# The norm gain of the first layer: into the frames, or into the weights

## The chip, the cores and the metric

One NeuronCore of a Trainium2 chip runs the whole program. Its engines are TensorE (PE, matmuls; its weight loads are listed as PEld), VectorE (DVE), ScalarE (ACT), GpSimd (POOL) and SyncE (SP, which here only issues DMAs). Each engine works through its own queue in order, and the queues meet only at semaphores. The metric is the time of one execution on the device, in microseconds.

## The reference, cut to what matters

One step of a two-layer encoder over 1024 prompt frames and 64 sample frames of width 1024. The change touches only the first lines of layer 0:

```python
def _rmsnorm(x, g):
    y = xf * lax.rsqrt(jnp.mean(xf * xf, axis=-1, keepdims=True) + EPS) * g
def _gdn_layer(x, norm_g, w_in, w_conv, ...):
    h = _rmsnorm(x, norm_g)
    proj = h @ w_in                      # 1024 -> 4096 q/k/v + 2048 z + 16 b + 16 a
    qkv, z, b, a = jnp.split(proj, ...)
    conv = silu(causal 4-tap convolution of qkv over time)
    q = _l2norm(q) * DK ** -0.5
    k = _l2norm(k)
```

The gain g multiplies the columns of x, and those are the rows of w_in. So (x·r·g) @ w_in is the same as (x·r) @ (g·w_in), with r the inverse root of a frame: the gain may be put on the frames or on the weights. Behind this follow a gated delta rule, a dense feed-forward, a second layer with attention and eight experts, and a last norm; they fill the time from about 750 us on and are the same in both kernels.

## The kernel before, in words

Frames come in 9 tiles of 128 rows (the last has 64). The work is a row of stages, each with a barrier of all engines ahead of it. Nothing is scheduled by a planner: each engine's order is the order of the code, and each wait is written by hand. Three stages matter.

**load** (line 222). For every tile t: SP loads the frames into `xin` (four buffers). ACT squares and sums them (`length`, line 308) and takes the root; DVE inverts it (line 340) and writes `xn` = frames × inverse root × gain in one instruction (line 344). PE turns the frames (`px`, line 264) and the normed frames (`ph`, line 274) to get channels on the partitions. Of the turned frames ACT copies one half to `xT` (line 315), DVE the other (line 350). Of the turned normed frames ACT writes the rounded part of `hT` (line 321) and DVE the remainder (line 357). Every fp32 product of this kernel is three fast ones: high × high, high × low, low × high (`split_product`, lines 210 to 212).

**gates** (line 376) multiplies `hT` with the last 32 columns of w_in, `wba`.

**project** (line 501) multiplies `hT` with the other 6144 columns, in 48 tiles of 128. Tile n = 2·i + u has buffers u = 0 or 1 of everything. Tiles 0 to 15 are q and k, 16 to 31 are v, 32 to 47 are z. The way of a tile of weights: ACT issues its load (`load_next`, line 712) at the start of the treatment of the tile two before it; ACT rounds it to `w_hi` (line 722); POOL subtracts to get `w_lo` (line 696); PE runs 72 matmuls on it (`product`). The way of a product: ACT copies it from PSUM to `xpad` (lines 729 to 731); POOL has put the three history columns and the taps `cw` there (`history`, lines 688 and 689) and saves the tail (691, 692); DVE runs the four taps (`conv`, lines 818 and 821), for which it waits on `hist_set` and `emptied`; ACT takes the silu (737) and issues the next load; SP stores it. For q and k tiles there is more: ACT squares (742), PE sums the squares with a matrix of ones in three blocks (`norms`, line 639), ACT takes Ln of each block (749) and one Exp (751), DVE scales (830). The third block uses the PSUM bank of the first, so it waits for the first Ln. The norms of tile n−1 are placed thus: blocks 0 and 1 after the product of tile n, block 2 inside the product of tile n+1, ahead of its k = 3.

In ACT's order the treatment of a q/k tile n is: issue the load of tile n+2, copy product n, round the weights of tile n+2, three Ln and an Exp for tile n−1, silu n, square n.

Of the kernel before, what the change touches and what calls it, by code (L numbers as in the profile page):

```python
# [11 lines left out]
ACT = mybir.ActivationFunctionType  # L12
# [209 lines left out]
def load_stage(nc, m, io, hT):  # L222
# [4 lines left out]
    with Stage(nc, "load") as st:  # L227
        rows = st.sb("rows", [N_GAINS, P])
        crow = st.sb("crow", [P, P])
        hrow = st.sb("hrow", [HIST * 32, P])  # L230
        xin, xn, gain = st.sb("xin", [P, XIN, D]), st.sb("xn", [P, 2, D]), st.sb("gain", [P, D])
        sq = st.sb("sq", [P, D])
# [4 lines left out]
        xl = [st.sem(f"frames_loaded{i}") for i in range(XIN)]  # L237
        squared, rooted, inverted, normed, x_turned, h_turned, h_rounded, h_split = (st.sem(n) for n in (
            "squared", "rooted", "inverted", "normed", "x_turned", "h_turned", "h_rounded", "h_split"))
        x_copied, gain_l = [st.sem(f"x_copied{h}") for h in range(2)], st.sem("gain_loaded")  # L240
        tiles_x = [io["x_prompt"][0, s:s + n, :] if s < PROMPT else io["x_sample"][0, :, :] for s, n in TILES]
        with st.block() as block:
            @block.sync
            def _(sp):
                sp.dma_start(m["const"][:, :], io["consts"][:, 0:CONST_W]).then_inc(const_l, 16)
                for t, (s, n) in enumerate(TILES):
# [4 lines left out]
                    sp.dma_start(xin[0:n, t % XIN, :], tiles_x[t]).then_inc(xl[t % XIN], 16)  # L251

            @block.tensor
            def _(pe):
                ident = m["const"][:, 0:P]

                def frames(t):
                    s, n = TILES[t]
                    pe.wait_ge(xl[t % XIN], PRE + 16 * (t // XIN + 1))
                    for h in range(2):  # L260
                        if t >= 1:
                            pe.wait_ge(x_copied[h], PRE + t)
                        for k in range(4):
                            last = pe.transpose(px[:, h, k * P:k * P + n], xin[0:n, t % XIN, (4 * h + k) * P:(4 * h + k + 1) * P], ident[0:n, 0:n])
                        last.then_inc(x_turned, 1)

                def unit(t):
                    s, n = TILES[t]
                    pe.wait_ge(normed, PRE + t + 1)
                    for h in range(2):  # L270
                        if t >= 2:
                            pe.wait_ge(h_split, PRE + 2 * (t - 2) + h + 1)
                        for k in range(4):
                            last = pe.transpose(ph[:, t % 2, h, k * P:k * P + n], xn[0:n, t % 2, (4 * h + k) * P:(4 * h + k + 1) * P], ident[0:n, 0:n])
                        last.then_inc(h_turned, 1)

                pe.wait_ge(const_l, PRE + 16)
                frames(0)
                frames(1)
                pe.wait_ge(small, PRE + 16 * 11)  # L280
                pe.transpose(pg[:, 0:N_GAINS], rows[:, :], ident[0:N_GAINS, 0:N_GAINS])
                pe.transpose(pg[:, 64:64 + P], crow[:, :], ident)
                pe.transpose(pg[:, 192:192 + HIST * 32], hrow[:, :], ident[0:96, 0:96]).then_inc(gturn, 1)
                for t in range(NT):
                    unit(t)
                    if t + 2 < NT:
                        frames(t + 2)

            @block.scalar
            def _(act):  # L290
                act.dma_start(gain[:, :], io["norm_attn"][0:1, :].broadcast_to([P, D])).then_inc(gain_l, 16)
                for at, name in ((G_ATTN0, "norm_attn"), (G_FFN0, "norm_ffn")):
                    act.dma_start(rows[at:at + 16, :], io[name].rearrange("l (k p) -> (l k) p", p=P)).then_inc(small, 16)
                for at, name in ((G_KV, "kv_norm"), (G_FINAL, "final_norm")):
                    act.dma_start(rows[at:at + 8, :], io[name].rearrange("(k p) -> k p", p=P)).then_inc(small, 16)
                act.dma_start(rows[G_ONORM:G_ONORM + 1, :], io["gdn_o_norm"]).then_inc(small, 16)
# [14 lines left out]

                def frames(t):
                    s, n = TILES[t]
                    act.wait_ge(x_turned, PRE + 2 * t + 1)
                    act.activation(m["xT"][:, 0:4, s:s + n], px[:, 0, :].rearrange("p (k c) -> p k c", c=P)[:, :, 0:n], ACT.Copy).then_inc(x_copied[0], 1)

                def rounding(t):
# [5 lines left out]
                act.wait_ge(eps_set, PRE + 1)  # L323
                for t in range(2):
                    length(t)
                    frames(t)
                for t in range(NT):
                    if t + 2 < NT:
                        length(t + 2)
                    rounding(t)  # L330
                    if t + 2 < NT:
                        frames(t + 2)
                act.wait_ge(small, PRE + 16 * 11)

            @block.vector
            def _(dve):
                def norm(t):
                    n = TILES[t][1]
                    dve.wait_ge(rooted, PRE + t + 1)
                    dve.reciprocal(rinv[0:n, t:t + 1], root[0:n, t:t + 1]).then_inc(inverted, 1)  # L340
                    dve.wait_ge(inverted, PRE + t + 1)
                    if t >= 2:
                        dve.wait_ge(h_turned, PRE + 2 * (t - 1))
                    dve.scalar_tensor_tensor(out=xn[0:n, t % 2, :], in0=xin[0:n, t % XIN, :], scalar=rinv[0:n, t:t + 1], in1=gain[0:n, :],
                                             op0=ALU.mult, op1=ALU.mult).then_inc(normed, 1)

                def frames(t):
                    s, n = TILES[t]
                    dve.wait_ge(x_turned, PRE + 2 * t + 2)
                    dve.tensor_copy(m["xT"][:, 4:8, s:s + n], px[:, 1, :].rearrange("p (k c) -> p k c", c=P)[:, :, 0:n]).then_inc(x_copied[1], 1)  # L350

# [7 lines left out]
                dve.memset(m["eps"][:, :], EPS).then_inc(eps_set, 1)  # L359
                dve.wait_ge(gain_l, PRE + 16)  # L360
                for t in range(2):
                    norm(t)
                    frames(t)
# [4 lines left out]
                for t in range(NT):  # L368
                    if t + 2 < NT:
                        norm(t + 2)  # L370
                    remainder(t)
                    if t + 2 < NT:
                        frames(t + 2)


def gates_stage(nc, m, hT, io):

    with Stage(nc, "gates") as st:
# [16 lines left out]
        with st.block() as block:  # L395
# [56 lines left out]
            def _(dve):  # L452
                v = Chain(dve, dv)
                w = Chain(dve, own)
                w(dve.memset(ba[:, :, :, :], 0.0))
                dve.wait_ge(w_loaded, PRE + 16)
                split_weights(dve, wba[:, :, :], wba_hi[:, :, :], wba_lo[:, :, :], w_rounded, w_split, 0)
                dve.wait_ge(summed, PRE + 1)
# [42 lines left out]
def project_stage(nc, m, hT, io):  # L501
# [5 lines left out]
    with Stage(nc, "proj") as st:  # L507
# [16 lines left out]
            "w_loaded", "tile_summed", "tile_emptied", "convolved", "silued", "tails_kept", "hist_set", "squared", "inverted", "united", "stored"))  # L524
        w_rounded, w_split = two("w_rounded"), two("w_split")
        zeroed, nsummed, rooted, own = (st.sem(n) for n in ("pad_zeroed", "norms_summed", "rooted", "vector_step"))
# [12 lines left out]
        with st.block() as block:  # L539
# [82 lines left out]
            def _(pe):  # L622
                def product(i, u, norms_of=None):
                    pe.wait_ge(w_split[u], PRE + i + 1)
                    pe.wait_ge(emptied[u], PRE + i)
                    for k in range(KD):
                        if k == 3 and norms_of is not None:
                            norms(*norms_of, (2,))
                        for b, (c, n) in enumerate(BLK):
                            last = split_product(pe, pm[:, u, b, 0:n], w_hi[:, u, k, :], w_lo[:, u, k, :], hT[:, 0, k, c:c + n], hT[:, 1, k, c:c + n], k == 0, k == KD - 1)  # L630
# [52 lines left out]
            def _(pool):  # L683
                def history(i, u):
# [7 lines left out]
                    pool.tensor_copy(m["tail"][:, 1, :, bass.ds(t, 1)].rearrange("p j o -> p (j o)"), xpad[:, u, PADW - HIST:PADW]).then_inc(kept[u], 1)  # L692

                def lower(i, u):
                    pool.wait_ge(w_rounded[u], PRE + i + 1)
                    pool.tensor_tensor(as_r(w_lo[:, u, :, :]), w[:, u, :, :], w_hi[:, u, :, :], ALU.subtract).then_inc(w_split[u], 1)

                pool.memset(xpad[:, :, 0:HIST], 0.0).then_inc(zeroed, 1)
                lower(0, 0)
                lower(0, 1)  # L700
                with pool.Fori(0, NC // 2) as i:
                    for u in range(2):
                        history(i, u)
                        lower(i + 1, u)
                with pool.Fori(NC // 2 + 1, N // 2) as i:
                    for u in range(2):
                        lower(i, u)

            @block.scalar
            def _(act):  # L710
# [7 lines left out]
                def round_next(i, u):  # L718

                    act.wait_ge(w_loaded[u], PRE + 16 * (i + 1))  # L720
                    act.wait_ge(done[u], PRE + i)
# [2073 lines left out]
```

## Time and profile before

| | us |
|---|---|
| median of 3 runs | 4524.06 (4520.68 to 4525.54) |
| the profiled execution | 4524.06, its span 4522.5 |
| PE busy | 4216.5 (93% of the span) |
| DVE / ACT / POOL busy | 2106.3 / 1614.2 / 898.1 |
| load and gates stages | 0 to 85 |
| project, q and k tiles | about 94 to 340 |
| project, v tiles | about 340 to 510 |

An engine's busy time over the whole span says little here: each stage has its own limit. In the timelines a row is: start, duration, engine, line, operation, what is written <- what is read, shape, count, and in brackets how long the engine was idle before it and what released it. Rows of PE overlap, since a matmul is issued while the one before it is still draining; the distance of the starts is the rate. "SPq" and "ACTq" are the queues that issue DMAs. "x2" behind a row is two instructions merged.

### The profile page before, as it was taken

What the parts mean: (1) busy time and instruction counts of PE and PEld (TensorE: products, weight loads), DVE (VectorE), ACT (ScalarE), POOL (GpSimd) and SP (SyncE); (2) the same over time, 40 slices, a digit from 0 to 9 for tenths busy, and PEclk for the clock granted to TensorE, in tenths of its full rate; (3) what the DMA queues carried; (4) which work ended last, traced back from release to release, by engine and by line L of the source; (5) the groups of instructions that cost most, each with busy time, mean ns of one, the idle gap of its engine ahead of it and who ended that gap; (6) DMA issues with size and microseconds to landing.
All of it is one profiled execution on the core that took longest, in us unless ns stands there. A gap on an engine that the chain in (4) does not pass through costs nothing. (4 is left out here: it accounts for less than half of the span.)

```text
span 4522.5 us, 84835 instructions
## 1 busy us (share of the span) xinstructions
PE 4216.5 (93%) x33666; PEld 4034.7 (89%) x33666; DVE 2106.3 (47%) x2822; ACT 1614.2 (36%) x2845; POOL 898.1 (20%) x657
## 2 busy tenths in 40 slices
PE   6999998998999999899888887999999999999992
PEld 4999997887989999899875786999999999999992
DVE  3555565765441111343336534444454545545554
ACT  3772332555210000221115323534343444444441
POOL 0334211442433323243211222000000000000001
PEclk8999999999999999999989987999999999999996
DMA  2223587665432222342200125556565666666675
GB/s 72 72 86 101 147 220 197 154 163 164 138 87 88 81 87 78 122 134 81 52 20 0 39 74 128 159 153 170 165 176 168 178 176 188 175 182 193 181 207 185
DMA packets 999020, 592.68 MB, mean 131 GB/s; under 512 B 114961, under 2 KB 957298, under 8 KB 998818
## 3 DMA queue, kind: packets, MB, share of 16 engines
q1 hardware_dynamic: 923824, 510.20, 40.7%
q10 hardware_dynamic: 65970, 52.44, 3.9%
q0 software_dynamic: 9024, 27.24, 1.9%
q8 instruction: 141, 2.31, 0.2%
q14 instruction: 61, 0.50, 0.0%
HBM read 493.67 MB, written 95.72 MB: 130 GB/s over the span
## 5 line engine op out<-in xcount | busy, mean ns | idle before, releaser
L2578 DVE TENSOR_TENSOR experts_w<-experts_raw,experts_w 128x1024 fp32r<-128x1024 f32 x352 | 415.4, 1222 | 139.1 <-ACT experts_w L2542 139.1
L210 PE MATMUL experts_pa<-experts_hx,experts_w 128*128 128x264 f32 (+6 forms) x1408 | 411.7, 292 | 2.9 <-DVE experts_w L2578 2.9
L210 PE MATMUL experts_pd<-experts_hid,experts_w 128*128 128x264 f32 (+6 forms) x1408 | 410.0, 291 | 0.0
L212 PE MATMUL experts_pa<-experts_hx,experts_w 128*128 128x264 f32 (+6 forms) x1408 | 409.0, 290 | 0.0
L211 PE MATMUL experts_pa<-experts_hx,experts_w 128*128 128x264 f32 (+6 forms) x1408 | 408.7, 290 | 0.0
L210 PE MATMUL experts_pb<-experts_hx,experts_w 128*128 128x264 f32 (+6 forms) x1408 | 408.7, 290 | 0.0
L211 PE MATMUL experts_pd<-experts_hid,experts_w 128*128 128x264 f32 (+6 forms) x1408 | 408.4, 290 | 0.0
L212 PE MATMUL experts_pd<-experts_hid,experts_w 128*128 128x264 f32 (+6 forms) x1408 | 408.1, 290 | 0.0
L212 PE MATMUL experts_pb<-experts_hx,experts_w 128*128 128x264 f32 (+6 forms) x1408 | 408.0, 290 | 0.0
L211 PE MATMUL experts_pb<-experts_hx,experts_w 128*128 128x264 f32 (+6 forms) x1408 | 407.6, 289 | 0.0
L210 PE MATMUL proj_pm<-hT,proj_w_hi 128*128 128x384 f32 (+1 forms) x1152 | 388.2, 337 | 0.0
L212 PE MATMUL proj_pm<-hT,proj_w_lo 128*128 128x384 f32 (+1 forms) x1152 | 379.9, 330 | 0.0
L211 PE MATMUL proj_pm<-hT,proj_w_hi 128*128 128x384 f32 (+1 forms) x1152 | 377.7, 328 | 0.0
L2542 ACT ACTIVATE experts_w<-experts_raw 128x1024 fp32r<-128x1024 f32 x352 | 351.7, 1047 | 0.8
L210 PE MATMUL ffnup_pm<-h_ffn,ffnup_w_hi 128*128 128x384 f32 (+1 forms) x1056 | 346.4, 328 | 4.0 <-POOL ffnup_w_lo L219 2.6
L212 PE MATMUL ffnup_pm<-h_ffn,ffnup_w_lo 128*128 128x384 f32 (+1 forms) x1056 | 348.8, 330 | 0.0
L211 PE MATMUL ffnup_pm<-h_ffn,ffnup_w_hi 128*128 128x384 f32 (+1 forms) x1056 | 347.0, 329 | 0.0
L2592 DVE TENSOR_TENSOR experts_w<-experts_raw,experts_w 128x1408 fp32r<-128x1408 f32 x128 | 202.3, 1622 | 197.6 <-ACT experts_w L2555 197.6
L2549 ACT ACTIVATE experts_hid<-experts_hf 128x264 f32 (+13 forms) x176 | 77.0, 437 | 545.7 <-DVE experts_hf L2584 545.7
L210 PEld LDWEIGHTS experts_pa<-experts_hx,experts_w 128*128 128x128 f32 x1408 | 265.7, 189 | 3.1 <-issue 3.0
L211 PEld LDWEIGHTS experts_pa<-experts_hx,experts_w 128*128 128x128 f32 x1408 | 265.8, 189 | 0.0
L212 PEld LDWEIGHTS experts_pa<-experts_hx,experts_w 128*128 128x128 f32 x1408 | 265.5, 189 | 0.0
(440 smaller groups left out, 10661.3 us busy)
## 6 DMA issues: line engine op xcount, KB each, us to landing
experts_raw<-in_moe_w SPq DMA_DIRECT2D x352, 512.0 KB, 4.7
experts_raw<-in_moe_w SPq DMA_DIRECT2D x128, 704.0 KB, 5.9
projected<-proj_out SPq DMA_DIRECT2D x48, 544.0 KB, 4.0
proj_w<-in_gdn_w_in ACTq DMA_DIRECT2D x48, 512.0 KB, 4.1
ffnup_w<-in_ffn_w SPq DMA_DIRECT2D x44, 512.0 KB, 5.0
ffndown_w<-in_ffn_w SPq DMA_DIRECT2D x32, 704.0 KB, 4.8
mixout_w<-in_gdn_w_out SPq DMA_DIRECT2D x32, 512.0 KB, 3.9
hidden<-ffnup_hid ACTq DMA_DIRECT2D x22, 544.0 KB, 2.8
```

The lines of the kernel that those rows point to most:

```text
L210: pe.matmul(out, as_r(w_hi), as_r(x_hi), start=first, stop=False)
L211: pe.matmul(out, as_r(w_hi), as_r(x_lo), start=False, stop=False)
L212: return pe.matmul(out, as_r(w_lo), as_r(x_hi), start=False, stop=last)
L2542: act.activation(as_r(w[:, u, 0, x, 0:KD, :]), raw[:, x, u, 0:KD, :], ACT.Copy).then_inc(rounded[x][u], 1)
L2549: act.activation(as_r(hid[:, 0, bass.ds(2 * i + u, 1), 0:cap].rearrange("p o c -> p (o c)")), hf[:, u, 0:cap], ACT.Copy).then_inc(hid_roun ...
L2578: dve.tensor_tensor(as_r(w[:, u, 1, x, 0:KD, :]), raw[:, x, u, 0:KD, :], w[:, u, 0, x, 0:KD, :], ALU.subtract).then_inc(split[x][u], 1)
L2592: dve.tensor_tensor(as_r(w[:, u, 1, x, :, :]), raw[:, x, u, :, :], w[:, u, 0, x, :, :], ALU.subtract).then_inc(split[x][u], 1)
```

## The change

The gain leaves the frames and goes onto the weights. In the load stage the `gain` tile and its load are gone; the multiplication by the inverse root alone moves from DVE to POOL; ACT's share of the `xT` copies moves to DVE. In the gates stage DVE multiplies `wba` by the gains. In the project stage POOL multiplies each of the 48 tiles of weights by the gains, in place, before ACT rounds it; it does so in `scale`, which stands ahead of `history` in POOL's order. Apart from the gain, block 2 of the norms moves from k = 3 to k = 1 of the product around it.

```diff
@@ load_stage
+            @block.gpsimd
+            def _(pool):
+                for t, (s, n) in enumerate(TILES):
+                    pool.wait_ge(inverted, PRE + t + 1)
+                    if t >= 2:
+                        pool.wait_ge(h_turned, PRE + 2 * (t - 1))
+                    pool.tensor_scalar(xn[0:n, t % 2, :], xin[0:n, t % XIN, :], rinv[0:n, t:t + 1], None, ALU.mult).then_inc(normed, 1)
...
-                act.dma_start(gain[:, :], io["norm_attn"][0:1, :].broadcast_to([P, D])).then_inc(gain_l, 16)
...
-                def frames(t):
-                    s, n = TILES[t]
-                    act.wait_ge(x_turned, PRE + 2 * t + 1)
-                    act.activation(m["xT"][:, 0:4, s:s + n], px[:, 0, :].rearrange("p (k c) -> p k c", c=P)[:, :, 0:n], ACT.Copy).then_inc(x_copied[0], 1)
...
-                    dve.wait_ge(inverted, PRE + t + 1)
-                    if t >= 2:
-                        dve.wait_ge(h_turned, PRE + 2 * (t - 1))
-                    dve.scalar_tensor_tensor(out=xn[0:n, t % 2, :], in0=xin[0:n, t % XIN, :], scalar=rinv[0:n, t:t + 1], in1=gain[0:n, :],
-                                             op0=ALU.mult, op1=ALU.mult).then_inc(normed, 1)
 
                 def frames(t):
                     s, n = TILES[t]
-                    dve.wait_ge(x_turned, PRE + 2 * t + 2)
-                    dve.tensor_copy(m["xT"][:, 4:8, s:s + n], px[:, 1, :].rearrange("p (k c) -> p k c", c=P)[:, :, 0:n]).then_inc(x_copied[1], 1)
+                    for h in range(2):
+                        dve.wait_ge(x_turned, PRE + 2 * t + h + 1)
+                        dve.tensor_copy(m["xT"][:, 4 * h:4 * h + 4, s:s + n], px[:, h, :].rearrange("p (k c) -> p k c", c=P)[:, :, 0:n]).then_inc(x_copied, 1)
@@ gates_stage
+                w(dve.tensor_tensor(wba[:, :, :], wba[:, :, :], m["gains"][:, G_ATTN0:G_ATTN0 + KD].unsqueeze(2).broadcast_to([P, KD, 2 * HV]), ALU.mult))
@@ project_stage
                     for k in range(KD):
-                        if k == 3 and norms_of is not None:
+                        if k == 1 and norms_of is not None:
                             norms(*norms_of, (2,))
...
+                def scale(i, u):
+                    pool.wait_ge(w_loaded[u], PRE + 16 * (i + 1))
+                    pool.tensor_tensor(w[:, u, :, :], w[:, u, :, :], m["gains"][:, G_ATTN0:G_ATTN0 + KD].unsqueeze(2).broadcast_to([P, KD, P]), ALU.mult).then_inc(w_gained[u], 1)
...
                 pool.memset(xpad[:, :, 0:HIST], 0.0).then_inc(zeroed, 1)
+                scale(0, 0)
+                scale(0, 1)
                 lower(0, 0)
                 lower(0, 1)
                 with pool.Fori(0, NC // 2) as i:
                     for u in range(2):
+                        scale(i + 1, u)
                         history(i, u)
                         lower(i + 1, u)
                 with pool.Fori(NC // 2 + 1, N // 2) as i:
                     for u in range(2):
+                        scale(i, u)
                         lower(i, u)
@@ scalar, round_next
-                    act.wait_ge(w_loaded[u], PRE + 16 * (i + 1))
+                    act.wait_ge(w_gained[u], PRE + i + 1)
                     act.wait_ge(done[u], PRE + i)
```

POOL's order in the project stage, first half of its loop over tiles 0 to 31. Before (`proj_w_lo` is the low part of the weights, `proj_convolved0` the semaphore of the taps, `proj_tile_emptied0` that of ACT's copies out of PSUM):

```order
L688 ISA [waits proj_convolved0]
L688 COPY proj_xpad<-hist 128x3
L689 REGISTER_ALU
L689 COPY proj_cw<-convw 128x4
L690 REGISTER_ALU
L691 REGISTER_ALU [waits proj_tile_emptied0]
L691 COPY tail<-proj_xpad 128x3
L692 ISA
L692 COPY tail<-proj_xpad 128x3
L695 REGISTER_ALU
L696 TENSOR_TENSOR proj_w_lo<-proj_w,proj_w_hi 128x1024 [waits proj_w_rounded0]
```

The same place of the kernel after (`proj_w_loaded0` is the semaphore of the load of weights):

```order
L689 TENSOR_TENSOR proj_w<-proj_w,gains 128x1024 [waits proj_w_loaded0]
L680 REGISTER_ALU
L681 ISA [waits proj_convolved0]
L681 COPY proj_xpad<-hist 128x3
L682 REGISTER_ALU
L682 COPY proj_cw<-convw 128x4
L684 REGISTER_ALU [waits proj_tile_emptied0]
L684 COPY tail<-proj_xpad 128x3
L685 ISA
L685 COPY tail<-proj_xpad 128x3
L692 REGISTER_ALU
L693 TENSOR_TENSOR proj_w_lo<-proj_w,proj_w_hi 128x1024 [waits proj_w_rounded0]
```

The multiplication stands first, with a wait on the weights of the tile two later; the history columns and the taps of this tile stand behind it.

PE's order in the product of a q/k tile, the two places between which the third block of the norms moves (the rows with + are the kernel after, those with - the kernel before; between the two places stand the 18 matmuls of k = 1 and k = 2):

```order
 L212 MATMUL proj_pm<-hT,proj_w_lo 128x320
+L631 ISA
+L632 MATMUL proj_pn<-proj_sq,const 128x320
 L210 MATMUL proj_pm<-hT,proj_w_hi 128x384
...
 L212 MATMUL proj_pm<-hT,proj_w_lo 128x320
-L638 ISA
-L639 MATMUL proj_pn<-proj_sq,const 128x320
 L210 MATMUL proj_pm<-hT,proj_w_hi 128x384
```

The block moves ahead of 18 matmuls, with its waits for the squares and for the first Ln; what is queued behind it is the rest of the product.

## Rows read from the trace of the kernel before

**Rows 1.** Page, part 1: busy us, share of the span, instructions:
```profile
PE 4216.5 (93%) x33666; PEld 4034.7 (89%) x33666; DVE 2106.3 (47%) x2822; ACT 1614.2 (36%) x2845; POOL 898.1 (20%) x657
```

**Rows 2.** Windows: us, then PE, PEld, DVE, ACT, POOL busy, clock, DMA share, GB/s:
```profile
118.00:340.00 222.00, 221.87 (x1253) 210.15 (x1251) 131.25 (x80) 176.96 (x223) 84.62 (x80) 1.00 0.25 80
340.00:484.00 144.00, 144.00 (x867) 144.00 (x865) 82.61 (x48) 40.70 (x72) 67.00 (x60) 1.00 0.33 97
514.00:518.00 4.00, 3.52 (x32) 3.25 (x32) 0.00 (x0) 0.00 (x0) 0.84 (x1) 0.57 1.25 191
```

**Rows 3.** Timeline, load stage, DVE: start us, duration us, line, operation:
```profile
28.91 0.15 DVE L340 RECIPROCAL load_rinv<-load_root 128x1 f32<-128x1 f32 x1
29.10 1.28 DVE L344 SCALAR_TENSOR_TENSOR load_xn<-load_xin,load_rinv,load_gain 128x1024 f32<-128x1024 f32 x1
30.30 1.28 DVE L357 TENSOR_TENSOR hT<-load_ph,hT 128x512 fp32r<-128x512 f32 x2
31.50 0.68 DVE L350 COPY xT<-load_px 128x512 f32<-128x512 f32 x1
32.09 0.15 DVE L340 RECIPROCAL load_rinv<-load_root 128x1 f32<-128x1 f32 x1
```

**Rows 4.** Timeline, ACT, one period of a q/k tile:
```profile
146.09 0.81 ACT L729 ACTIVATE proj_xpad<-proj_pm 128x768 f32<-128x768 f32 x1 [0.86 <-PE proj_pm L212]
...
148.52 1.06 ACT L722 ACTIVATE proj_w_hi<-proj_w 128x1024 fp32r<-128x1024 f32 x1 [1.23 <-DMA proj_w<-in_gdn_w_in]
...
150.90 1.05 ACT L749 ACTIVATE proj_rinv<-proj_pn,eps 128x384 f32<-128x384 f32 x2
152.41 0.53 ACT L749 ACTIVATE proj_rinv<-proj_pn,eps 128x320 f32<-128x320 f32 x1 [0.46 <-PE proj_pn L639]
...
156.68 1.06 ACT L737 ACTIVATE proj_out<-proj_acc 128x1024 f32<-128x1024 f32 x1
...
158.49 0.39 ACTq L712 DMA_DIRECT2D proj_w<-in_gdn_w_in  x1
```

**Rows 5.** Timeline, PE, the same period:
```profile
145.89 1.45 PE L639 MATMUL proj_pn<-proj_sq,const 128*128 128x384 f32 x4
...
148.67 0.34 PE L210 MATMUL proj_pm<-hT,proj_w_hi 128*128 128x384 f32 x1
...
151.67 0.70 PE L639 MATMUL proj_pn<-proj_sq,const 128*128 128x320 f32 x2
```

**Rows 6.** Tile proj_w and lines 821, 1719, 1099: ns min/median/max:
```profile
L696 POOL TENSOR_TENSOR proj_w_lo<-proj_w,proj_w_hi x16: 2395/3412/3511, 121.2 to 329.8; 128x1024 fp32r<-128x1024 f32 x16
...
DMA to landing us min/median/max: 3.8/4.0/4.3
...
L821 DVE SCALAR_TENSOR_TENSOR proj_acc<-proj_xpad,proj_cw,proj_acc x96: 1354/1357/3584, 108.6 to 524.8; 128x1091 f32<-128x1091 f32 x96
...
L1719 POOL TENSOR_TENSOR heads_w<-heads_w,gains x12: 1891/1896/2939, 2165.7 to 2304.0; 128x1024 f32<-128x1024 f32 x12
...
L1099 POOL COPY delta_kst<-delta_qk x34: 607/612/616, 773.4 to 1071.6; 128x512 f32<-128x512 f32 x34
```

**Rows 7.** Timeline, value tiles, DVE:
```profile
449.53 0.80 DVE L818 TENSOR_SCALAR proj_acc<-proj_xpad,proj_cw 128x1091 f32<-128x1091 f32 x1 [5.10 <-ACT proj_xpad L731]
450.36 6.16 DVE L821 SCALAR_TENSOR_TENSOR proj_acc<-proj_xpad,proj_cw,proj_acc 128x1091 f32<-128x1091 f32 x3
```

**Rows 8.** Timeline, value tiles, ACT:
```profile
456.84 0.38 ACTq L712 DMA_DIRECT2D proj_w<-in_gdn_w_in  x1
```

**Rows 9.** DMA view, value tiles: KB each, median us to landing:
```profile
proj_w<-in_gdn_w_in ACTq DMA_DIRECT2D x12, 512.0 KB, 4.2
```

**Rows 10.** Timeline, start of the projection stage:
```profile
90.52 4.67 POOL L696 TENSOR_TENSOR proj_w_lo<-proj_w,proj_w_hi 128x1024 fp32r<-128x1024 f32 x2 [5.26 <-ACT proj_w_hi L722]
...
93.91 0.74 PE L210 MATMUL proj_pm<-hT,proj_w_hi 128*128 128x384 f32 x1
```

**Rows 11.** Timeline, PE, before the second set of scores:
```profile
514.48 3.63 PE L664 MATMUL proj_pn<-proj_kq 128*64 128x128 f32 x32 [4.24 <-DMA proj_kq<-projected]
```

More of the change, by code:

```diff
@@ L230, in load_stage @@
         hrow = st.sb("hrow", [HIST * 32, P])
-        xin, xn, gain = st.sb("xin", [P, XIN, D]), st.sb("xn", [P, 2, D]), st.sb("gain", [P, D])
+        xin, xn = st.sb("xin", [P, XIN, D]), st.sb("xn", [P, 2, D])
         sq = st.sb("sq", [P, D])
@@ L237, in load_stage @@
         xl = [st.sem(f"frames_loaded{i}") for i in range(XIN)]
-        squared, rooted, inverted, normed, x_turned, h_turned, h_rounded, h_split = (st.sem(n) for n in (
-            "squared", "rooted", "inverted", "normed", "x_turned", "h_turned", "h_rounded", "h_split"))
-        x_copied, gain_l = [st.sem(f"x_copied{h}") for h in range(2)], st.sem("gain_loaded")
+        squared, rooted, inverted, normed, x_turned, x_copied, h_turned, h_rounded, h_split = (st.sem(n) for n in (
+            "squared", "rooted", "inverted", "normed", "x_turned", "x_copied", "h_turned", "h_rounded", "h_split"))
         tiles_x = [io["x_prompt"][0, s:s + n, :] if s < PROMPT else io["x_sample"][0, :, :] for s, n in TILES]
@@ L261, in frames @@
                         if t >= 1:
-                            pe.wait_ge(x_copied[h], PRE + t)
+                            pe.wait_ge(x_copied, PRE + 2 * (t - 1) + h + 1)
                         for k in range(4):
@@ L290, in _ @@
             def _(act):
-                act.dma_start(gain[:, :], io["norm_attn"][0:1, :].broadcast_to([P, D])).then_inc(gain_l, 16)
[L292 to L295, printed above, removed]
+                for at, gain in ((G_ATTN0, "norm_attn"), (G_FFN0, "norm_ffn")):
+                    act.dma_start(rows[at:at + 16, :], io[gain].rearrange("l (k p) -> (l k) p", p=P)).then_inc(small, 16)
+                for at, gain in ((G_KV, "kv_norm"), (G_FINAL, "final_norm")):
+                    act.dma_start(rows[at:at + 8, :], io[gain].rearrange("(k p) -> k p", p=P)).then_inc(small, 16)
                 act.dma_start(rows[G_ONORM:G_ONORM + 1, :], io["gdn_o_norm"]).then_inc(small, 16)
@@ L323, in _ @@
                 act.wait_ge(eps_set, PRE + 1)
-                for t in range(2):
-                    length(t)
-                    frames(t)
+                length(0)
+                length(1)
                 for t in range(NT):
@@ L330, in _ @@
                     rounding(t)
-                    if t + 2 < NT:
-                        frames(t + 2)
                 act.wait_ge(small, PRE + 16 * 11)
@@ L336, in _, with invert @@
             def _(dve):
-                def norm(t):
+                def invert(t):
                     n = TILES[t][1]
@@ L359, in _ @@
                 dve.memset(m["eps"][:, :], EPS).then_inc(eps_set, 1)
-                dve.wait_ge(gain_l, PRE + 16)
                 for t in range(2):
-                    norm(t)
+                    invert(t)
                     frames(t)
@@ L369, in _ @@
                     if t + 2 < NT:
-                        norm(t + 2)
+                        invert(t + 2)
+                        frames(t + 2)
                     remainder(t)
-                    if t + 2 < NT:
-                        frames(t + 2)
 def gates_stage(nc, m, hT, io):
@@ L524, in project_stage @@
             "w_loaded", "tile_summed", "tile_emptied", "convolved", "silued", "tails_kept", "hist_set", "squared", "inverted", "united", "stored"))
-        w_rounded, w_split = two("w_rounded"), two("w_split")
+        w_gained, w_rounded, w_split = two("w_gained"), two("w_rounded"), two("w_split")
         zeroed, nsummed, rooted, own = (st.sem(n) for n in ("pad_zeroed", "norms_summed", "rooted", "vector_step"))
```

## The prediction, made before the changed kernel was run

> **What bounds the kernel now.** I read the page's busy times first [rows 1]: PE works 93% of the span, so what counts is a stretch where PE waits or runs at the low clock; 4216.5 of 4522.5 us leaves 306 us for both kinds of gap over the whole program. The change lies in the first 550 us, so the windows came next [rows 2]. While q and k tiles run (118 to 340 us) PE is busy 221.87 of 222 us, while v tiles run 144.00 of 144, both at clock 1.00. PE is the bound there and a wait added on its way is paid in full. The other engines are busy for 28% to 80% of these windows; that average hides how they are strung together, so the timelines of one period came third.
>
> A q/k tile comes every 13.9 us (POOL's 16 subtractions start from 121.2 to 329.8 us [rows 6], 208.6 over 15). ACT's rows of that period form a ring [rows 4]. The load of the next weights is issued (158.49); 4.0 us later it has landed (row "DMA to landing" in [rows 6]) and ACT, which had waited 1.23 us for it, rounds it (148.52 in the period shown); from there Ln, Exp and silu follow without a hole but 0.46 us, to 156.68; 1.81 us after that, when the silu is done, the next load is issued. 4.0 + 8.16 + 1.81 = 13.97 us. So the ring through the load takes as long as PE's tile. It has under half a microsecond to give away, and that is the row a reader should stop at: PE 100% busy does not mean that the others have room.
>
> In the v tiles the ring is another. Taps from 449.53 to 450.36 + 6.16 = 456.52 [rows 7], load issued at 456.84, 0.32 later [rows 8], landed after 4.2 [rows 9]. The taps do not wait for the weights now: DVE had waited for ACT's copy out of PSUM [rows 7]. The period is PE's: 72 matmuls, 12.0 us.
>
> **The change, part by part.**
>
> *Weights × gain on POOL, q/k tiles.* 16 instructions of 128x1024, two SBUF inputs, one of them the gains spread over the columns. The heads stage has the same one: 1891/1896/2939 ns, minimum, median, maximum [rows 6]. I take 1.9, since at that moment (right after a landing, taps of the tile before long over) DVE has nothing with two inputs to run; 2.94 is the upper end, and 0 the lower one if the load came early. It stands between landing and rounding, so the ring becomes 4.0 + 0.1 (a hop) + 1.9 + 8.16 − 0.1 (norm block earlier, below) + 1.81 = 15.9 us, against 13.9: 2.0 us a tile. The queue behind the waiting instruction on POOL matters too: history and taps of the current tile, for which DVE waits. They are free only at the end of the multiplication plus some 0.35 us; taps then end 0.35 + 7.0 = 7.35 after it, and ACT's Ln-Exp way takes 0.1 + 8.06 to its silu. So in q/k tiles ACT's way stays the longer one. First tile 2.0, then 15 × 2.0, in all 32.
>
> *The norm block at k = 1.* PE reaches k = 1 at 148.67, 2.78 after the product's end at 145.89, and reached k = 3 at 151.67 [rows 5]. It needs the first Ln, which ends with the first half of 150.90 + 1.05 [rows 4], about 151.45: just in time for k = 3, 2.8 us late for k = 1. With ACT at its earliest (three copies from 146.09, rounding 1.07 later) the Ln still ends 4.2 after the product, so at least 1.5 us of waiting a tile is certain, 15.3 a period, whatever the weights do. This does not add to the ring: 15.9 is the longer. PE takes its wait of 15.9 − 13.8 = 2.1 us here, ahead of k = 1, and since the rounding then starts 1.85 after the product's end instead of 2.63, products end 0.8 later than the ring alone would have it. The early block gives back 0.1: ACT's 0.46 us before the third Ln shrinks to some 0.35.
>
> *The same multiplication, v tiles.* Here POOL's order bites: the taps of tile n wait on history n, that on the gain of tile n+2, that on its load, and the load is issued only after silu n−1, which waits on the taps of n−1. Ring: 4.2 + 0.1 + 1.9 + 0.35 + 7.0 + 0.3 = 13.85 us against 12.0. From tile 16 to 30 that is 14 × 1.85 = 26; with the 0.8 from above, and 0.7 because taps that started 1.4 after the product's end (ACT's three copies) now start 2.1 after it, 27.5. PE can run ahead of this ring for two or three tiles, since its weights are split about 5 us after the product before last, 7 before it asks for them; but it loses that again at the last v tiles, where the scores need keys that are stored after silu 30 and loaded back. There PE waits 4.24 us even now [rows 11]. So the lag of the taps counts whole.
>
> *z tiles.* No taps and no history, so nothing waits for POOL but the rounding, and only the weights' own way gets longer, beside a product of 12 us. I take 0; were the landing last there too, 1.9 on 16 tiles, 30, which is rival B's size.
>
> *Start of the project stage.* POOL now does both multiplications before the first subtraction. The first weights have landed when ACT rounds, 1.14 before 90.52 [rows 10], 89.4. Then 2 × 1.9 + 2.35 (half of the pair's 4.67) makes 95.6, where PE starts at 93.9 today: +1.6.
>
> *Gates.* One more DVE instruction over 128x256, at the rate of these rows 0.3 to 0.5: +0.45, on the path.
>
> *Load stage.* DVE is back to back: a tile every 32.09 − 28.91 = 3.18 us [rows 3]. Out goes 1.28, in comes another copy of 0.68, so some 2.6 a tile. POOL's new instruction has one tensor input: between 2 × 0.61 = 1.22 (its copy of half the size) and 1.9 [rows 6], below 2.6 at either end. Seven tiles × 0.55 = −3.8; if the hops to POOL and back show, 0. ACT loses 0.6 a tile there, which nobody waits for.
>
> *Clock.* After PE's 4.24 us of waiting at 510 it runs at a granted 0.57 for 4 us [rows 2], so part of it at 1.2 GHz. The wait there grows to over 10 us; the slow stretch gets some 2 us longer: +1. Waits of 2 us may or may not lower it; see the rivals.
>
> Sum, against the execution in the profile (4524.06, span 4522.5, which is also the median of the three runs): 32 + 27.5 + 1.6 + 0.45 − 3.8 + 1 = +59. Forecast 4583 us.
>
> **A rule weighed.** The subtraction on POOL takes 2395 ns at the least and 3511 at the most, and DVE's taps 1354 to 3584 [rows 6]: in each case a difference of about the other one's length. The Trainium skill, "SBUF — State Buffer", section "Who interferes with whom", says that a DVE instruction with two SBUF inputs and a GpSimd instruction that reads SBUF exclude each other, the second one waiting until the first has ended. By that rule, the trace agrees, with its 2.4 and 3.5 us. It makes rival B below if the multiplication meets the taps.
>
> **The rivals.**
>
> A. *Only the norm block costs.* The load would be early enough that POOL's work is hidden. Then 15.3 − 13.9 = 1.4 × 16 = 22, v tiles 0: 4524 + 22 + 1.6 + 0.45 − 3.8 = 4544. Against it: ACT waits 1.23 us for the landing as it is.
>
> B. *POOL and DVE collide.* Each of some 30 multiplications takes 2.9 instead of 1.9 [rows 6]: 30 more, 4613. For it: it happens to the subtraction in most tiles. Against: the multiplication follows a load that is issued when the taps are over.
>
> C. *The short waits lower the clock.* If PE ran 3.4 us at 1.2 GHz after each wait in q/k tiles, it would lose 1.7 on top of the 15.3 that the block at k = 1 makes certain, 17.0 in place of 15.9: 16 × 1.1 = 18, 4601. The v tiles have 1.8 us to hide it.
>
> D. *Not slower: the z tiles swallow it.* One mechanism, one place: if the z tiles were paced by the chain of score transfers and not by products, the lag of 59 us would sit in waits that PE has there anyway, and what is left would be load, start and gates, −1.8: 4522. It decides from 59 us of such waits on. For it: PE's wait of 4.24 us for keys [rows 11]. Against it: this is the only kind of wait there and a few us long, all idle and slow time of PE in the whole program is 306 us, and those keys are themselves stored after silu 30, so the chain starts as late as the tiles do.
>
> **How the numbers follow.** Forecast 62% (own range 4569 to 4597, from 0.45 us either way on 30 rings), A 13%, B 12%, C 9%, D 4%. Range 4548 to 4608: it takes in nearly all of C, most of the way to B, and the upper side of A. Faster or slower by over 0.2% is 9 us, about what a measurement of this kernel can tell from no change. D lies within that, so its 4% is nearly all "same", and the other cases are all slower; I leave 0.02 for faster. Faster 0.02, same 0.04, slower 0.94.
>
> **What would show it.** In the profile after: POOL's multiplication by the gains near 1.9 us, released by the load; ACT's rounding released by POOL and no longer by the DMA; PE idle about 2 us a tile before the third norm block, released by ACT's Ln; 16 subtractions of q/k tiles some 15.9 us apart, those of v tiles 13.9; DVE's first tap released by POOL instead of ACT in the v tiles; the wait before the second scores over 10 us; the load stage 3 to 4 us shorter. If the subtractions stay 13.9 and 12.0 us apart, the rings are not the bound and the forecast falls; if the v tiles stay at 12.0 and the q/k tiles rise to 15.3, it is A.

## The result, and the profile after

| | before | after |
|---|---|---|
| median | 4522.37 (4519.66 to 4525.54) | 4595.12 (4590.17 to 4601.97) |
| span of the profiled execution | 4522.5 | 4594.7 |
| ratio of the medians | | 1.0162 (95%: 1.0144 to 1.0179) |

The kernel became 72.7 us slower; 59 were forecast, and 4595 lies inside the range. The starts of the stages, from the first matmul of each (us; for the project stage the first one on real weights), say where the time came from:

| first matmul of | before | after | difference |
|---|---|---|---|
| load | 9.53 | 7.40 | −2.1 |
| gates | 48.42 | 44.59 | −3.8 |
| project | 93.91 | 91.40 | −2.5 |
| first scores (behind the v tiles) | 496.09 | 550.48 | +54.4 |
| second scores | 514.48 | 580.52 | +66.0 |
| delta rule | 761.36 | 829.09 | +67.7 |
| experts | 2751.21 | 2821.22 | +70.0 |

All but a few us arises between 91 and 581 us. From the start of the delta rule to the first matmul of the experts it took 1992 us in place of 1990; in the profiled executions of the other kernels below the same stretch took 1989.6 to 1994.7, so these 2 us cannot be told from scatter.

Part 1 of the page after (busy us, share, instructions), against [rows 1]. PE has 13 us more of busy time, and its idle time grew from 306 to 365 us:

```profile
PE 4229.5 (92%) x33666; PEld 4043.3 (88%) x33666; DVE 2119.3 (46%) x2823; ACT 1609.9 (35%) x2836; POOL 949.9 (21%) x714
```

Windows after: us, then PE, PEld, DVE, ACT, POOL busy, granted clock, DMA share, GB/s. These are the q/k tiles, the v tiles and the second scores of [rows 2], at their new places:

```profile
118.00:360.00 242.00, 212.13 (x1136) 197.92 (x1136) 122.31 (x75) 165.29 (x207) 77.44 (x90) 0.96 0.21 65
380.00:540.00 160.00, 148.73 (x873) 146.69 (x872) 81.39 (x47) 39.08 (x70) 56.93 (x69) 0.99 0.28 84
580.00:584.00 4.00, 3.48 (x32) 3.28 (x32) 0.00 (x0) 0.00 (x0) 0.00 (x0) 0.50 1.23 188
```

PE, busy for every microsecond of both stretches before, is now idle for 30 of 242 us and 11 of 160, and the clock is no longer 1.00. POOL, which got the new work, is at 32% and 36%: no engine is full.

POOL after, one period of the q/k tiles (timeline; in brackets the idle time before and what ended it):

```profile
215.61 1.90 POOL L689 TENSOR_TENSOR proj_w<-proj_w,gains 128x1024 f32<-128x1024 f32 x1 [9.49 <-DMA proj_w<-in_gdn_w_in]
...
218.69 2.35 POOL L693 TENSOR_TENSOR proj_w_lo<-proj_w,proj_w_hi 128x1024 fp32r<-128x1024 f32 x1 [0.66 <-ACT proj_w_hi L723]
231.69 1.90 POOL L689 TENSOR_TENSOR proj_w<-proj_w,gains 128x1024 f32<-128x1024 f32 x1 [10.65 <-DMA proj_w<-in_gdn_w_in]
```

ACT in the same period:

```profile
217.54 1.06 ACT L723 ACTIVATE proj_w_hi<-proj_w 128x1024 fp32r<-128x1024 f32 x1 [0.56 <-POOL proj_w L689]
...
225.67 1.06 ACT L738 ACTIVATE proj_out<-proj_acc 128x1024 f32<-128x1024 f32 x1
227.46 0.38 ACTq L713 DMA_DIRECT2D proj_w<-in_gdn_w_in  x1
```

This is the ring of the prediction, closed: 215.61 multiply, 1.93 later round, 8.13 later silu, 1.79 later issue, 4.23 later the next multiplication: 16.08 us. POOL stands idle for over 10 of them, waiting for the load, which is what a ring of latencies looks like.

PE after, where it waits in that ring, once with a consequence for the clock and once without:

```profile
154.42 1.44 PE L632 MATMUL proj_pn<-proj_sq,const 128*128 128x320 f32 x2 [2.24 <-ACT proj_rinv L750]
155.19 0.99 PE L210 MATMUL proj_pm<-hT,proj_w_hi 128*128 128x384 f32 x1
155.97 0.52 PE L211 MATMUL proj_pm<-hT,proj_w_hi 128*128 128x384 f32 x1
...
220.56 0.81 PE L632 MATMUL proj_pn<-proj_sq,const 128*128 128x320 f32 x2 [2.02 <-ACT proj_rinv L750]
220.96 0.58 PE L210 MATMUL proj_pm<-hT,proj_w_hi 128*128 128x384 f32 x1
221.37 0.34 PE L211 MATMUL proj_pm<-hT,proj_w_hi 128*128 128x384 f32 x1
```

After the first wait the same matmul takes 0.52 in place of 0.34 us: from 154.4 to 157.8 the granted clock is 0.50 of full speed (1.2 GHz), as it is at five of the sixteen waits for the first Ln, for 3.4 us each time. The tiles behind those come 16.9 to 17.0 us after their forerunners, the others 16.0 to 16.4; the mean is 16.4.

The v tiles after, engine by engine, against [rows 7] and [rows 8]:

```profile
420.57 1.90 POOL L689 TENSOR_TENSOR proj_w<-proj_w,gains 128x1024 f32<-128x1024 f32 x1 [8.72 <-DMA proj_w<-in_gdn_w_in]
422.41 0.19 POOL L681 COPY proj_xpad<-hist 128x3 f32 x1
422.54 0.19 POOL L682 COPY proj_cw<-convw 128x4 f32 x1
...
434.54 1.90 POOL L689 TENSOR_TENSOR proj_w<-proj_w,gains 128x1024 f32<-128x1024 f32 x1 [8.50 <-DMA proj_w<-in_gdn_w_in]
```
```profile
422.92 0.79 DVE L819 TENSOR_SCALAR proj_acc<-proj_xpad,proj_cw 128x1091 f32<-128x1091 f32 x1 [7.14 <-POOL proj_cw L682]
423.74 6.23 DVE L822 SCALAR_TENSOR_TENSOR proj_acc<-proj_xpad,proj_cw,proj_acc 128x1091 f32<-128x1091 f32 x3
```
```profile
430.09 1.06 ACT L738 ACTIVATE proj_out<-proj_acc 128x1024 f32<-128x1024 f32 x1 [6.53 <-DVE proj_acc L822]
430.28 0.38 ACTq L713 DMA_DIRECT2D proj_w<-in_gdn_w_in  x1
```

DVE's first tap, released by ACT's copy before, is now released by POOL's copy of the taps, and that stands behind the multiplication. From the multiplication to the first tap it is 2.35 us, to the end of the taps 7.05, to the issue of the load 0.31, and the next multiplication starts 4.26 after the issue: 13.97 us. The mean of the v tiles is 14.0.

The waits between 90 and 560 us (engine, line, waited for: total, times, longest), and what ends it all at the second scores:

```profile
POOL proj_w L689 <- DMA proj_w<-in_gdn_w_in: 274.3, 30, 11.3
...
DVE proj_acc L819 <- POOL proj_cw L682: 106.1, 15, 8.0
...
ACT proj_w_hi L723 <- POOL proj_w L689: 55.9, 24, 4.5
...
PE proj_pn L632 <- ACT proj_rinv L750: 31.3, 16, 3.7
...
PE proj_pm L210 <- POOL proj_w_lo L693: 13.0, 9, 2.1
```
```profile
580.52 3.68 PE L657 MATMUL proj_pn<-proj_kq 128*64 128x128 f32 x32 [15.90 <-DMA proj_kq<-projected]
```

PE itself waits 31.3 us for the first Ln and 13.0 for split weights (1.7 of these before the first product); the lag of the taps, which PE had outrun, comes in at the second scores, 15.90 us in place of 4.24 [rows 11].

The load stage after: POOL's new instruction in its tile view (ns minimum/median/maximum), then DVE's timeline for one tile:

```profile
L258 POOL TENSOR_SCALAR load_xn<-load_xin,load_rinv x9: 2837/2847/2852, 11.7 to 34.5; 128x1024 f32<-128x1024 f32 x8, 64x1024 f32<-64x1024 f32 x1
```
```profile
27.65 1.29 DVE L344 COPY xT<-load_px 128x512 f32<-128x512 f32 x2
28.86 1.28 DVE L351 TENSOR_TENSOR hT<-load_ph,hT 128x512 fp32r<-128x512 f32 x2
30.05 0.15 DVE L338 RECIPROCAL load_rinv<-load_root 128x1 f32<-128x1 f32 x1
30.47 1.29 DVE L344 COPY xT<-load_px 128x512 f32<-128x512 f32 x2 [0.27 <-PE load_px L271]
```

A tile takes 2.82 us (30.47 − 27.65). That is the pace of POOL's 2.85; DVE's work has holes.

### The profile page after: what moved, and what is told of

It is laid out like the page before. It is cut to its first block and busy times, and to the rows that moved or that the text cites. A ratio compares the mean times of both kernels' runs of the same rounds, so it can differ in the third digit from the quotient of the medians.

```text
span 4594.7 us, 84888 instructions
## 1 busy us (share of the span) xinstructions
PE 4229.5 (92%) x33666; PEld 4043.3 (88%) x33666; DVE 2119.3 (46%) x2823; ACT 1609.9 (35%) x2836; POOL 949.9 (21%) x714
```

## The experiments

The theory is that of two rings: the multiplication lengthens the closed chain load, multiply, round, silu, issue in the q/k tiles, and through POOL's order load, multiply, history, taps, issue in the v tiles. The rivals are that the block at k = 1 is the cause, that POOL and DVE collide, that POOL's throughput is what counts, and the low clock.

A period is the mean distance between the starts of POOL's subtractions, number 3 to 18 for q/k and 19 to 31 for v (counted from 0). Each ratio is to executions of the kernel before on the same chip.

| kernel | median, us | ratio (95%) | q/k period | v period |
|---|---|---|---|---|
| before | 4522.37 | | 13.9 | 12.0 |
| after | 4595.12 | 1.0162 (1.0144 to 1.0179) | 16.4 | 14.0 |
| before, block at k = 1 | 4550.81 | 1.0064 (1.0048 to 1.0081) | 15.5 | 12.0 |
| after, block at k = 3 | 4591.84 | 1.0149 (1.0132 to 1.0166) | 16.2 | 14.1 |
| after, history first | 4566.41 | 1.0099 (1.0082 to 1.0116) | 16.1 | 12.1 |
| after, gain twice | 5207.39 | 1.1511 | 18.3 | 16.0 |
| early load, all tiles | 4540.22 | 1.0034 (1.0022 to 1.0046) | 14.0 | 12.0 |
| no gain | 4785.96 | 1.058 | 13.9 | 12.0 |
| before, gain loaded last | 4522.57 | 0.9994 (0.9985 to 1.0003) | 13.9 | 12.0 |
| early load, q/k/v tiles | 4530.09 | 1.0016 (1.0007 to 1.0025) | 14.0 | 12.0 |

**The norm block alone.** Before, with one line changed:

```diff
-                        if k == 3 and norms_of is not None:
+                        if k == 1 and norms_of is not None:
```

> The kernel before with only the third norm block moved to k = 1. Ring theory: the load is landed 2.6 us after a product's end as before, the rounding starts between 1.3 and 2.6, so PE waits at least 1.5 us ahead of k = 1; q/k period 15.3 to 15.6, v period 12.0; 22 to 27 us over before (4545 to 4550). Rival (the block's place costs nothing, the whole loss of the change is POOL's multiplication): q/k period 13.9, time as before.

4550.81. PE waits 1.35 us in the period shown below and 22.3 us in all sixteen. Only the first of these waits (1.90 us) was followed by a stretch at 1.2 GHz, from 122.4 to 125.8. The v tiles kept their 12.0. PE's timeline of this kernel:

```profile
154.26 0.81 PE L639 MATMUL proj_pn<-proj_sq,const 128*128 128x320 f32 x2 [1.35 <-ACT proj_rinv L749]
```

So the block costs 28 us by itself. That is more than rival A's 22: the first period, with the slow stretch in it, takes 17.0 us, and PE's wait at the second scores grows from 4.24 to 6.74.

**The change without the block.** After, with `k == 3`.

> The changed kernel with the third norm block back at k = 3. Ring theory: the ring load, multiplication, rounding, Ln, Exp, silu is 16.0 us with or without it, so q/k and v periods stay at 16.0 and 14.1 and the time stays within 8 us of the changed kernel's (4587 to 4600), PE's wait merely moves from k = 1 to k = 3. Rival (the two edits add up): 22 to 25 us less, about 4571.

4591.84, 3 us less than after. The two costs don't add: 28 and 69 by themselves, 73 together. PE's waits between 90 and 560 us here (engine, line, waited for: total, times, longest):

```profile
PE proj_pn L632 <- ACT proj_rinv L750: 25.9, 16, 2.3
PE proj_pm L210 <- POOL proj_w_lo L693: 15.8, 9, 2.9
```

Where the ring is longer than the block's own chain, PE's wait only changes place: it still waits for the first Ln in each of the sixteen periods, but ahead of k = 3 instead of k = 1. Low-clock stretches appear here as well, four of them in the q/k tiles, at waits of 2.1 to 2.2 us.

**History first.** After, with POOL's two small copies ahead of the multiplication:

```diff
                 def history(i, u):
...
+                    scale(i + 1, u)
...
-                        scale(i + 1, u)
```

> The changed kernel with POOL's two small copies (history columns, taps' weights) and their signal ahead of the multiplication, the two tail copies behind it; nothing else. Ring theory: the taps no longer wait for the load, so the v period falls from 14.1 to 12.0 to 12.5 (the multiplication may now meet the taps and take up to 2.9), and the wait before the second scores to 4 to 6 us; the q/k period stays near 16. Time 4565 to 4573. Rival (the v tiles lose by the multiplication's own length on the way load to split to PE, or by POOL being full): v period stays at 14, time as the changed kernel's.

4566.41. The q/k tiles stay at 16.1 and the v tiles fall from 14.0 to 12.1, their products to 12.0; PE's wait at the second scores falls from 15.90 to 6.14:

```profile
552.42 3.68 PE L657 MATMUL proj_pn<-proj_kq 128*64 128x128 f32 x32 [6.14 <-DMA proj_kq<-projected]
```

POOL does exactly the same work. The 28.7 us that the v tiles and the scores behind them cost are therefore paid for the order on POOL, not for the length of its work. Some multiplications now do meet the taps (up to 2.95 us in place of 1.90), and the products stay 12.0 apart. This separates the rings from each other and from any theory of POOL's throughput.

**The gain applied twice.** A second multiplication behind the first, on the same tile, so the weights are wrong by a factor of the gain:

```diff
+                    pool.tensor_tensor(w[:, u, :, :], w[:, u, :, :], m["gains"][...]...).then_inc(w_once[u], 1)
+                    pool.wait_ge(w_once[u], PRE + i + 1)
```

> The changed kernel with POOL's multiplication by the gains done twice in a row (the gain is applied twice to the projection's weights). Ring theory: every ring grows by 1.9 to 2.0 us: q/k period 18.2, v period 16.0; 16 + 14 rings give 57 to 62 us over the changed kernel, 4650 to 4660, the z tiles add nothing. Rival (the loss comes from the norm block, the clock or the moved load stage, and the multiplication is mostly hidden): under 20 us more.

The total is of no use: the number of experts' blocks depends on the data, and here 440 weight tiles of experts are split where the other kernels split 352. Up to the delta rule the program does the same work. There the periods grew by 1.8 and 2.0, as a ring says; the delta rule starts at 903.13, 74.0 after that of the changed kernel. The forecast up to there was 57 to 62. From the first product to the second scores, where the rings are, it is 59.4 of the 74.0. The excess stands at both edges, which I had counted as nothing: 4.7 before the first product (96.13 against 91.40), where two more multiplications and a stretch at 1.2 GHz come first, and 9.9 between the second scores and the delta rule, in the z tiles.

**No gain at all.** Neither the weights nor `wba` are multiplied, the block is at k = 3, the load stage is the new one.

> The changed kernel without any multiplication by the gain (neither in the projection nor in the gates stage; the gain is left out of the result) and with the norm block at k = 3: the changed load stage alone. Ring theory: periods 13.9 and 12.0 as before, the stages up to the gates' first matmul 4.3 us shorter (3.8 of the changed kernel plus its one DVE multiplication), 4 us under before, 4516 to 4520. Rival (the moved work of the load stage costs something further on): not faster than before.

Again the experts get another share of blocks (396), and only the stages can be read. Periods of 13.9 and 12.0, delta rule at 750.87: 10.5 us earlier than before. So the rest of the change, the load stage, gives 4 us at the gates and 5 at the project stage (88.86 against 93.91), and the gain's multiplications are what takes the 16.2 and 14.1 of the kernel with the block at k = 3. The other 5 of the 10.5 us arise behind the second scores, in z tiles where nothing was changed. That stretch took 241.3 to 246.9 us in the four kernels that don't multiply there (the kernel before has the longest), so a difference of a few us in it says nothing.

**Gain loaded last.** In the changed kernel the first matmul had come 2.1 us earlier, which nobody had forecast. This is the kernel before with the load of the gain (one row of 4 KB spread over 128 partitions) moved behind the small loads:

```diff
-                act.dma_start(gain[:, :], io["norm_attn"][0:1, :].broadcast_to([P, D])).then_inc(gain_l, 16)
                 for at, name in ((G_ATTN0, "norm_attn"), (G_FFN0, "norm_ffn")):
...
+                act.dma_start(gain[:, :], io["norm_attn"][0:1, :].broadcast_to([P, D])).then_inc(gain_l, 16)
```

> The kernel before with the load of the broadcast gain issued last of ACT's loads instead of first. In the changed kernel, which has no such load, the first matmul comes at 7.4 us instead of 9.5. If the 512 KB that this load writes delay the first frames, the first matmul comes near 7.4 here too, and the first normed tile waits for the gain instead; the time is 0 to 2 us lower. If the earlier start has another reason (a shorter DMA program, chance), the first matmul stays near 9.5.

4522.57, no difference. Its timeline of PE and DVE shows both halves:

```profile
7.46 1.94 PE L264 MATMUL load_px<-const,load_xin 128*128 128x128 f32 x8 [7.46 <-DMA load_xin<-in_x_prompt]
...
14.56 0.16 DVE L340 RECIPROCAL load_rinv<-load_root 128x1 f32<-128x1 f32 x1 [12.51 <-DMA load_gain<-in_norm_attn]
```

The first matmul starts at 7.46, as in the changed kernel. So it was this load that had held up the first frames and constants. But the gain itself is then late, and DVE waits for it; the gates start at 49.31.

**Early load, all tiles.** After, block at k = 3, and the load of tile n+3 issued right behind the rounding of tile n+2 in ACT's order (`load_ahead`), instead of at the start of the next treatment, for all 48 tiles:

```diff
                 def empty(i, u):
-                    load_next(i, u)
...
                     round_next(i + 1, u)
+                    load_ahead(i, u)
```

> The changed kernel with the norm block at k = 3 and each load of weights issued by ACT some 9 us earlier: right after the rounding for tile n+2 comes the load for tile n+3, in the same two buffers. Ring theory: the weights land and are multiplied under the product, both rings open, PE is the bound again: q/k period 13.8 to 13.9, v period 12.0, PE's waits before the norm block gone. What is left of the change is its load stage, gates and start, -2.5 us against the kernel before: 4516 to 4524. Rival (POOL's multiplication costs by colliding with DVE's taps for the shared ports, wherever it stands): taps 2 us longer, v period 13 or more, 4540 and up.

This opens both rings, and the periods are back at 14.0 and 12.0 with every multiplication still there. What it does to POOL, DVE and ACT can be seen in POOL's row of the tile view of the weights, then in the timelines of DVE in a v tile and of ACT in a q/k tile:

```profile
L689 POOL TENSOR_TENSOR proj_w<-proj_w,gains x48: 1891/2946/2952, 84.6 to 726.6; 128x1024 f32<-128x1024 f32 x48
```
```profile
449.64 0.80 DVE L829 TENSOR_SCALAR proj_acc<-proj_xpad,proj_cw 128x1091 f32<-128x1091 f32 x1 [3.72 <-ACT proj_xpad L737]
450.48 7.68 DVE L832 SCALAR_TENSOR_TENSOR proj_acc<-proj_xpad,proj_cw,proj_acc 128x1091 f32<-128x1091 f32 x3
```
```profile
224.70 1.28 ACT L744 ACT_TABLE_LOAD   x1 [0.69 <-DVE proj_acc L832]
```

Now the multiplication meets the taps: 2.95 in place of 1.90 us, and three taps 7.68 in place of 6.23. The Trainium skill, "SBUF — State Buffer", section "Who interferes with whom", says of a two-input DVE instruction and a GpSimd instruction that reads SBUF that they shut each other out; by that rule, the trace agrees, with 2.95 and 7.68. In the v tiles these collisions cost no time: the products stay 12.0 us apart. In the q/k tiles they cost a little. ACT waits 0.7 to 0.8 us for the taps in seven of them, every second one, and the products come 13.8 and 14.2 us apart by turns, where most were 13.8 before. The 4516 to 4524 us expected were missed, by 16: the first scores start at 496.07, level with before although the project stage began 3.2 us earlier (90.72), and the delta rule starts at 775.39, 14.0 late. PE's timeline in the z tiles shows the wait:

```profile
705.78 2.52 PE L657 MATMUL proj_pn<-proj_kq 128*64 128x128 f32 x24 [3.63 <-DMA proj_kq<-projected]
```

Such gaps of over 1.2 us add up to 12.2 between 590 and 770 us, and at two of them the clock falls for 3.4 us. In the kernel before there is no gap of that length between 560 and 750, and with the gain loaded last there are two, 4.6 us in all.

**Early load, q/k/v tiles only.** The same, with the z tiles' loads where the changed kernel has them.

> As the kernel with early loads (changed kernel, norm block at k = 3, loads issued after the rounding), but only for the q, k and v tiles; the z tiles issue their loads where the changed kernel does. There the early loads had pushed the keys' loads of the scores back (PE waited 12.2 us for them over five places in the z tiles, against 1.9). Ring theory: rings open in q/k and v tiles, z tiles as before, so the multiplication on POOL costs nothing at all; what is left is load stage, gates and start: the delta stage starts 1 to 3 us earlier than in the kernel before, time 4518 to 4523, a ratio of 0.999 to 1.000. Rival (in z tiles it is not the moment of the load but POOL's multiplication meeting DVE's solves that costs): 8 us or more over the kernel before, near 4535.

4530.09, 5 us above the kernel before on the same chip (4524.8), where level or a little faster was expected. It is also the most scattered: 4520.88 to 4539.05 over 11 executions, against 4518.14 to 4528.19 over 15. The profiled execution is the fastest, at 4520.88; in it the delta rule starts at 760.09, 1.3 before that of the kernel before, so it can't show what the others lose. The work is denser in the z tiles (between 600 and 760 us DVE is busy 111.9 of 160 us, 107.7 before; POOL 40.8, 23.7 before) and still more so in the q/k tiles (between 118 and 340 DVE 153.6, 131.3 before; POOL 153.0, 84.6 before), but that either is the cause is not shown and stays open. No version tried beats the kernel before.

## Why the prediction was right, and where it was not

Sign, range and the two rings held, and the forecast was 12 to 14 us short. Point by point:

- **The ring of the q/k tiles.** Shown: it is closed as described, and opening it by an earlier load gives 14.0 again. The term was too small: 16 × (16.4 − 13.9) = 40 us, not 32. The terms measured in an undisturbed period are 4.23 + 1.93 + 8.13 + 1.79 = 16.08 against 15.9; the landing, 4.0 in the forecast, was 4.2. The other part is the clock: about a third of the tiles lost 0.9 us to a stretch at 1.2 GHz. That is rival C, put at 9% and 18 us: it came in at five tiles of sixteen, 5 us. In place of "C or not C" it should have stood in the sum with a share.
- **The norm block.** Right that it does not add: 3 us on top of the ring. Its own price, which nobody pays in the changed kernel, is 28 us.
- **The ring of the v tiles.** Shown by the history put first. 14 × (14.0 − 12.0) = 28 against 27.5. PE ran ahead of the ring for five tiles, not two or three, before it first waited for split weights; as the lag of the taps counts, that changed nothing.
- **POOL's multiplication** takes 1.90 us, as the heads stage's does; rival B (2.9) did not come about, because the ring itself keeps the multiplication apart from the taps. It came about when the load was early, and then cost nothing in the v tiles and little in the q/k tiles (14.0 against 13.9). So the price of a collision is not the longer duration that the rows show.
- **z tiles.** 0 forecast; from the second scores to the delta rule it is +1.7 (248.6 against 246.9), which is less than the scatter of 5.6 among kernels that do the same there. The cover is thin, as gain twice (258.5) and early loads (260.7) show.
- **Second scores**: a wait of over 10 us forecast, 15.90 measured; rival D fell. The slow stretch behind it lasts about half a microsecond longer than before, where +1 had been put.
- **Start and gates**: 1.6 forecast for the start, 1.3 measured (project − gates: 46.8 against 45.5). DVE's multiplication of `wba` takes 0.42 us against 0.45; it stands ahead of the gates' first matmul, so it is already in the −3.8 that is measured there.
- **Load stage.** −3.8 was forecast for the stage alone; measured is −3.8 with the 0.45 of the gates in it, so some −4.3. That the two are so near is luck: two errors nearly cancel. The step that failed is the price of `xn` on POOL, bounded at 1.22 to 1.9 from rows of other forms: it takes 2.85 us, outside both ends, and POOL, not DVE, is the bound, so that a tile gains 0.35 in place of 0.55, some 2.2 us over the stage. The other 2.1 came from the load that went away, and I had not looked at what else lands while it does.

The sum by what was measured: 40 + 28 + 1.3 − 3.8 = 65.5 at the second scores (66.0 measured); 1.7 behind them, and the last 4 us fall in stages that the change does not touch.

## What to carry to other kernels

An engine at 100% in a window, with all others under 80%, may still sit beside a ring of latencies that is as long as its own period. Add up such rings before putting anything into them, and ask of an instruction added to a half idle queue what stands behind it there: two copies of 0.19 us behind a waiting multiplication cost 29 us. What opened the rings here was an earlier issue of the load, with every instruction as long as before or longer; but it used up slack elsewhere, in the z tiles.

## What the runs showed of the hardware

- A multiplication by one scalar per partition on POOL takes 2.85 us for 128x1024, more than the two-input multiplication of the same size there (1.90).
- A row of 4 KB loaded to all 128 partitions (512 KB written) delayed the loads beside it: the first matmul starts 2.1 us earlier without it, or with it last.
- Waits of PE of about 2 us came with 3.4 us at 1.2 GHz in some cases and in others not: at 5 of the 16 waits for the first Ln in the changed kernel, at the first (1.90 us) in the kernel before with the block at k = 1. None came with the waits of 1.35 us, and none with the longest, 3.68 us.
- The time of this program depends on the data: 352, 396 or 440 weight tiles of experts.
